# First output product between the last two units of the scan, its weight block split during the scan; the decays' maximum on ScalarE and the mask product on VectorE

## The diff under test

The mask product (`weigh`) moves from GpSimd to VectorE. VectorE's maximum (`bound`) goes; instead ScalarE adds the cumulated decay and cuts at zero (Relu, eight instructions, one for each head), and takes the exponential of all heads in one instruction. Block 0 is loaded at unit 0 of the last group, into the room of the column weights, and split in four parts in units 3 to 6; blocks 1, 2 and 3 follow at units 6 and 7. The pieces begin with (0, 0), (1, 0), (0, 1), (1, 1). Half of the first piece's product is put between units 7 and 8, and in the last group the turned rows come behind `close_unit`. The second gate block is loaded and split later, in the gate stage. `zlate` gets room of its own.

```diff
-        PIECES = [(t, x) for t in range(NY - 2) for x in range(2)] + [(t, x) for x in range(2) for t in (NY - 2, NY - 1)]
+        pair_of = lambda t: [(t, 0), (t + 1, 0), (t, 1), (t + 1, 1)]
+        PIECES = pair_of(0) + [(t, x) for t in (2, 3) for x in range(2)] + pair_of(NY - 2)
...
         def first_pieces(sp):
 
             sp.wait_ge(q["x_full"], NG * NU)
-            stored_y(sp, NY * (NG - 1) + 1)
+            stored_y(sp, 2 * NY - 1)
             load_piece(sp, 0)
             load_piece(sp, 1)
...
+        def out_half(pe, n, j):
+
+            t, x = PIECES[n]
+            r = YR[t]
+            pe.wait_ge(q["piece_low"], n + 1)
+            if t >= 2:
+                pe.wait_ge(q["out_added"], t - 1)
+            return three_passes(pe, bank[0:r, 2 * (t % 2) + j, :], yh[:, n % 2, :, 0:r], yl[:, n % 2, :, 0:r], 2 * x + j, x == 0, x == 1)
+
         def rest_tensor(pe, turn_y):
-            turn_y(NG * NY - 2)
...
             for n, (t, x) in enumerate(PIECES):
...
                 for j in range(2):
-                    if n == 0 and j == 1:
+                    if n == 0 and j == 0:
+                        continue
+                    if n == 1 and j == 0:
+                        turn_y(NG * NY - 2)
+                        pe.wait_ge(q["xt_ready"], NG * NU)
+                    if n == 1 and j == 1:
                         turn_y(NG * NY - 1)
+                        pe.wait_ge(q["yT_ready"], NG * NY)
+                    last = out_half(pe, n, j)
...
         # scalar, gate stage (vector alike): the second gate block
-            block_high(act, GATE0 + 1)
...
+                if u == 2:
+                    block_high(act, GATE0 + 1)
...
         # sync, in the units of the scan
+                    if g == NG - 1 and u == 0:
+                        sp.wait_ge(q["item_full"], column_items(NG * CF - 1))
+                        sp.wait_ge(q["conv_done"], NG * CF)
+                        load_block(0)
                     if g == NG - 1 and u == 7:
                         first_pieces(sp)
                         load_block(2)
+                        load_block(3)
...
                     if g == NG - 1 and u == NY:
                         sp.wait_ge(q["item_full"], len(ITEMS))
-                        for b in range(2):
-                            load_block(b)
+                        load_block(1)
...
         # gpsimd
-            def weigh(n):
...
         # scalar
             def decay(n):
                 g, u = divmod(n, NU)
                 r, w = rows(u), width(u)
-                act.wait_ge(q["max_ready"], n + 1)
+                act.wait_ge(mix_landed[n % 3], 16 * (n // 3 + 1))
                 for hh in range(HG):
                     v = mix[0:r, n % 3, hh * w:(hh + 1) * w]
-                    last = act.activation(v, v, ACT.Exp, scale=-1.0, bias=nac[0:r, u, g * HG + hh:g * HG + hh + 1])
-                last.then_inc(q["e_ready"], 1)
+                    last = act.activation(v, v, ACT.Relu, bias=pac[0:r, u, g * HG + hh:g * HG + hh + 1])
+                chain(last)
+                v = mix[0:r, n % 3, 0:HG * w]
+                act.activation(v, v, ACT.Exp, scale=-1.0).then_inc(q["e_ready"], 1)
...
+                    if g == NG - 1 and u == 7:
+                        piece_high(act, 0)
                     if u > SPARSE + 1:
                         take_y(g * NY + tile_of(u) - 2)
...
-                    if n == NG * NU - 1:
-
-                        piece_high(act, 0)
-                        block_high(act, 0)
+                    if g == NG - 1 and SPARSE <= u < SPARSE + PARTS:
+                        block_high(act, 0, [u - SPARSE])
+                    if g == NG - 1 and u == 7:
+                        block_high(act, 1)
+                        piece_high(act, 1)
...
         # vector
-            def bound(n):
+            def weigh(n):
...
-                dve.wait_ge(mix_landed[n % 3], 16 * (n // 3 + 1))
-                v = mix[0:r, n % 3, 0:HG * w].rearrange("p (h l) -> p h l", h=HG)
-                dve.tensor_tensor(v, v, bc(nac[0:r, u, g * HG:(g + 1) * HG], r, HG, w), ALU.max).then_inc(q["max_ready"], 1)
+                dve.wait_ge(q["e_ready"], n + 1)
+                dve.wait_ge(q["cbm_ready"], n + 1)
+                mv = mix[0:r, n % 3, 0:HG * w].rearrange("p (h l) -> p h l", h=HG)
+                dve.tensor_tensor(mv, mv, over(cbm[0:r, n % 2, 0:w], r, HG, w), ALU.mult).then_inc(q["m_ready"], 1)
...
-                    if u + 2 < NU:
-                        bound(n + 2)
+                    if u + 1 < NU:
+                        weigh(n + 1)
                     if g == NG - 1:
                         if u >= SPARSE:
                             take_rows(n)
                         add_state(n)
+                        if u == 7:
+                            piece_low(dve, 0)
...
                     if u >= SPARSE:
                         gate_rows(n)
+                    if g == NG - 1 and SPARSE <= u < SPARSE + PARTS:
+                        block_low(dve, 0, [u - SPARSE])
+                    if g == NG - 1 and u == 7:
+                        block_low(dve, 1)
+                        piece_low(dve, 1)
...
         # tensor
-                    if u > SPARSE + 1:
+                    if u > SPARSE + 1 and g < NG - 1:
                         turn_y(g * NY + tile_of(u) - 2)
                     close_unit(n0 + u)
+                    if u > SPARSE + 1 and g == NG - 1:
+                        turn_y(g * NY + tile_of(u) - 2)
+                    if u == NU - 2 and g == NG - 1:
+                        pe.wait_ge(q["item_taken"], len(ITEMS))
+                        out_half(pe, 0, 0)
```

More of the change, by code:

```diff
@@ L263, in trunk_kernel @@
         cbm = sb("cbm", [P, 2, P])
+        zlate = placed("zlate", sb.at, [P, 3, GW])
         uPH = sb("uPH", [P, KT, PACK], FR)
         uPL = sb("uPL", [P, KT, PACK], FR)
-        dtv, dta, ea, nac, dend, dec = (sb(n, [P, NU, NH]) for n in ("dtv", "dta", "ea", "nac", "dend", "dec"))
+        dtv, dta, ea, pac, dend, dec = (sb(n, [P, NU, NH]) for n in ("dtv", "dta", "ea", "pac", "dend", "dec"))
         vec = sb("vec", [P, 3, NH])
@@ L277, in trunk_kernel @@
         acT = placed("acT", XDT0, [P, TW])
-        zlate = placed("zlate", WX0 + 6 * 4 * KT * P, [P, 3, GW])
         sq = placed("sq", S1, [P, 3, TOK])
@@ L283, in trunk_kernel @@
         SLOTS = (8 * KT * TOK, 0, BLOCKB, WX0)
-        slot_of = [SLOTS[b % 4] if b < KV0 else SLOTS[(b - KV0 + 2) % 3] for b in range(BLOCKS)]
-        before = [-1] * 4 + [0, 1, 2, 4, 5] + [b - 3 for b in range(KV0 + 3, BLOCKS)]
+        slot_of = [SLOTS[(b - 1) % 4 if b < GATE0 else b % 4] if b < KV0 else SLOTS[(b - KV0 + 2) % 3] for b in range(BLOCKS)]
+        before = [-1] * 4 + [1, 2, 3, 4, 5] + [b - 3 for b in range(KV0 + 3, BLOCKS)]
         wr = [placed(f"wr{b}", slot_of[b], [P, KT, 512]) for b in range(BLOCKS)]
@@ L362, in trunk_kernel @@
             wxh_ready wxl_ready wz_landed wzh_ready wzl_ready item_full item_taken conv_done conv_ready
-            xpk_ready x_full xt_ready bc_full btok_ready cbm_ready xdt_ready max_ready e_ready m_ready xdtd_ready skip_ready
+            xpk_ready x_full xt_ready bc_full btok_ready cbm_ready xdt_ready  e_ready m_ready xdtd_ready skip_ready
             yo_done yd_full st_full faded hT_ready hS_ready hT_stored hS_stored h0_landed nw_landed taken gated ssy_ready msy_ready ry_ready yn_ready
@@ L597, in first_pieces, with first_row @@
             sp.wait_ge(q["x_full"], NG * NU)
-            stored_y(sp, NY * (NG - 1) + 1)
+            stored_y(sp, 2 * NY - 1)
             load_piece(sp, 0)
             load_piece(sp, 1)
-        def first_inputs(sp, load_block):
+        def first_row(sp):
             sp.wait_ge(q["skip_ready"], NG * NY)
@@ L605, in first_inputs @@
             sp.wait_ge(q["gated"], NG * NY)
-            load_block(3)
             load_row(sp, 0)
@@ L616, in rest_sync @@
                     load_row(sp, n // 2)
-            for b in (GATE0, GATE0 + 1):
-                load_block(b)
+            load_block(GATE0)
             sp.wait_ge(q["piece_done"], 2 * NY)
@@ L621, in rest_sync @@
             sp.dma_start(plew0[:, :, :], a["plew"][0]).then_inc(q["ple_landed"], 16)
+            load_block(GATE0 + 1)
             load_block(KV0)
-            used(sp, 3)
+            used(sp, 0)
             for j, n in enumerate(("k_norm_w", "a_q_norm_w")):
@@ L813, in turn @@
             last.then_inc(q["turn_full"], 1)
+        def out_half(pe, n, j):
[5 more added lines that the diff above has]
+            return three_passes(pe, bank[0:r, 2 * (t % 2) + j, :], yh[:, n % 2, :, 0:r], yl[:, n % 2, :, 0:r], 2 * x + j, x == 0, x == 1)
         def rest_tensor(pe, turn_y):
-            turn_y(NG * NY - 2)
-            pe.wait_ge(q["item_taken"], len(ITEMS))
             pe.wait_ge(q["btok_ready"], NG * NU)
-            pe.wait_ge(q["xt_ready"], NG * NU)
             pe.wait_ge(q["cbm_ready"], NG * NU)
```

(36 more changed lines are left out.)

## The program it belongs to

```python
acum = jnp.cumsum(dt * A.reshape(g, r), axis=2)
seg = acum[:, :, :, None] - acum[:, :, None, :]
decay_ls = jnp.exp(jnp.where(causal, seg, -jnp.inf))
xdt = x * dt[..., None]
cb = jnp.einsum('bclgn,bcsgn->bclsg', C, B)
y_diag = jnp.einsum('bclsgr,bcsgrp->bclgrp', cb[..., None] * decay_ls, xdt)
...
y = (y_diag + y_off) + xh * d_skip
y = y * silu(z)
yg = yg * lax.rsqrt(mean(yg * yg) + EPS)          # in each of 4 groups
return (yg * norm_w) @ out_w                       # then h = h + out, ple_add(h)
```

## The kernel as it stood

| | before |
|---|---|
| time, median of 3 | 1192.01 us (1189.01 to 1195.16) |
| profiled execution, its own time | 1198.99 us |
| its span, core 3 (slowest) | 1197.2 us, mean granted clock 0.951 |
| spans of the 8 cores | 1177.0 to 1197.2 us, clock 0.951 to 0.973 |
| TensorE matmul busy | 1143.8 us, 96% |
| VectorE busy | 724.6 us, 61% |
| ScalarE busy | 554.3 us, 46% |
| GpSimd busy | 240.9 us, 20% |
| DMA | 116.67 MB, mean 97 GB/s |

### One profiled run, no edit

The page is one execution under the profiler, slowest core; times in us unless marked ns, Lnnn a source line. Parts: engine busy times, 40 slices in busy tenths (PEclk is TensorE's granted clock), DMA queues, the critical chain, the costliest instruction groups (busy, mean ns, idle before and its releaser), DMA issues.

```text
span 1197.2 us, 16072 instructions; the slowest of 8 cores (1177.0 to 1197.2 us)
## 1 busy us (share of the span) xinstructions
PE 1143.8 (96%) x6090; PEld 921.4 (77%) x6090; DVE 724.6 (61%) x1148; ACT 554.3 (46%) x1166; POOL 240.9 (20%) x212
## 2 busy tenths in 40 slices
PE   7999999999998999999997999999999999989988
PEld 7899778997788877997774788886777666659754
DVE  6487368974689637886577511251454589967623
ACT  6254565435644356454474311152344557755522
POOL 0100365003650045400553000000002133300000
PEclk8999999999999999999885888999999999999999
DMA  8112141612416134150239412161224254570220
GB/s 237 66 48 65 40 74 39 178 36 49 78 36 168 36 50 78 41 145 2 65 69 270 136 53 88 54 225 67 102 88 127 96 200 161 190 255 27 65 75 19
DMA packets 63630, 116.67 MB, mean 97 GB/s; under 512 B 25562, under 2 KB 47522, under 8 KB 59458
## 3 DMA queue, kind: packets, MB, share of 16 engines
q1 hardware_dynamic: 63554, 115.65, 33.8%
HBM read 102.27 MB, written 13.36 MB: 97 GB/s over the span
## 4 chain that ended last, share of the span: by engine, by line
PE 51%; DVE 3%; issue 3%; ACT 1%; DMA 1%; POOL 1%; DVEq 0%; ACTq 0%; POOLq 0%
PE bank L565 12%; PE bank L566 11%; PE bank L567 11%; PE bank L854 2%; PE bank L966 1%; PE bank L2147 1%; PE bank L812 1%; PE bank L2157 1%; PE bank L2104 1%; PE bank L2105 1%; PE bank L2106 1%; PE bank L951 1%; PE bank L2081 1%; PE bank L2083 1%; PE bank L2082 1%
## 5 line engine op out<-in xcount | busy, mean ns | idle before, releaser
L2081 PE MATMUL bank<-uH,wxh 128*128 128x344 f32 x536 | 178.5, 333 | 10.5 <-DVE wxl L1750 7.4
L2083 PE MATMUL bank<-uH,wxl 128*128 128x344 f32 x536 | 173.9, 324 | 0.0
L2082 PE MATMUL bank<-uL,wxh 128*128 128x344 f32 x536 | 173.8, 324 | 0.0
L1504 POOL TENSOR_TENSOR mix<-mix,cbm 128x1024 f32<-128x1024 f32 (+2 forms) x36 | 62.5, 1737 | 327.5 <-ACT mix L1671 327.3
L2081 PEld LDWEIGHTS bank<-uH,wxh 128*128 128x128 f32 x536 | 103.1, 192 | 15.3 <-issue 9.3
L2082 PEld LDWEIGHTS bank<-uL,wxh 128*128 128x128 f32 x536 | 103.0, 192 | 0.8 <-issue 0.7
L2083 PEld LDWEIGHTS bank<-uH,wxl 128*128 128x128 f32 x536 | 103.0, 192 | 0.0
L1843 DVE SCALAR_TENSOR_TENSOR xbc<-raw,cw,xbc 128x1035 f32<-128x1035 f32 x72 | 93.5, 1298 | 2.6
L556 DVE SCALAR_TENSOR_TENSOR wl<-wr,gk,wh 128x512 fp32r<-128x512 f32 x120 | 81.1, 748 | 11.2 <-ACT wh L545 10.8
L565 PE MATMUL bank<-wh,yh 128*128 128x512 f32 (+1 forms) x192 | 80.5, 419 | 2.4 <-DVE wl L553 2.4
L565 PE MATMUL bank<-wh,uqH 128*40 128x512 f32 (+1 forms) x200 | 80.6, 403 | 1.2 <-DVE uqL L513 1.2
(11 more groups left out here) (309 smaller groups left out, 2590.5 us busy)
## 6 DMA issues: line engine op xcount, KB each, us to landing
wr<-in_wblk SPq DMA_DIRECT2D x21, 2048.0 KB, 10.7
wx<-in_win SPq DMA_DIRECT2D x24, 512.0 KB, 6.2
mix<-scratch_acum SPq DMA_DIRECT2D x20, 512.0 KB, 5.7
wz<-in_wz SPq DMA_DIRECT2D x4, 2048.0 KB, 12.4
scratch_yT<-yT SPq DMA_DIRECT2D x20, 256.0 KB, 5.9
yin<-scratch_yT SPq DMA_DIRECT2D x10, 512.0 KB, 4.0
h<-in_xr SPq DMA_DIRECT2D x5, 512.0 KB, 5.0
scratch_h<-h SPq DMA_DIRECT2D x5, 512.0 KB
```

Of the source, the lines that this page charges most:

```text
L1504: pool.tensor_tensor(mv, mv, over(cbm[0:r, n % 2, 0:w], r, HG, w), ALU.mult).then_inc(q["m_ready"], 1)
L2081: pe.matmul(to, wxh[:, n % 3, k, :], high, start=(k == 0), stop=False)
L2082: pe.matmul(to, wxh[:, n % 3, k, :], low, start=False, stop=False)
L2083: last = pe.matmul(to, wxl[:, n % 3, k, :], high, start=False, stop=(k == KT - 1))
```

## A guess before measuring

TensorE, busy for 96% of the span, was taken to bound the kernel. Gains of 2 + 6 us and about 1 us of slow clock made 9 us, less 1 us lost in earlier groups: 8 us, so 1184 us, between 1176 and 1193.

## Measured

The edit saved 1.4% of the run time.

| | before | changed |
|---|---|---|
| time, median | 1193.59 us (1189.01 to 1324.09) | 1175.50 us (1174.73 to 1193.77) |
| ratio to before | | 0.9859, 95% interval 0.9818 to 0.9900 |
| profiled execution, its own time | 1198.99 us | 1175.62 us |
| its span, slowest core | 1197.2 us (core 3) | 1173.8 us (core 2) |
| spans of the 8 cores | 1177.0 to 1197.2 us | 1164.2 to 1173.8 us |

Over cores 4 to 7 of before the mean span is 1180.1 us, over the 8 cores of the changed kernel 1168.8 us: 11.3 us, where the ratio of the times makes 16.8 us of 1192.01 us, with 11.9 to 21.7 us in its interval.

What follows compares the result with a forecast made beforehand.

Steps and rivals of the forecast that it cites:

- 1 us lost by the swap in the earlier groups: Earlier groups, where projections fill TensorE: ScalarE gets one more exponential, about 1 us, VectorE trades 1.21 for 1.2; 1 us lost.
- ScalarE's longer decays hold up the evacuation of PSUM: Strongest rival: ScalarE and VectorE block in unit 7 and delay PSUM evacuation 0.4 us a unit; 1198 us; slower 0.09.
- The pieces land at 634, the half starts at 637, and 9 us are gained: End of the last group's scan: one 2 MB block ahead of the pieces, not two, lets the product start earlier; 9 us.
- A half product between units 7 and 8: Last group's scan: 24 matmuls, about 8 us, ahead of unit 8; fifteen halves left near 649, before sixteen at 651.4.
- 1 us of slow clock no longer paid: Behind the end of the last group's scan: about 1 us of slow TensorE clock saved, counted within the 9 us.

## Looking back

### Why the prediction was too cautious: the gain came through TensorE's clock, and the engine swap was part of it

**The main cause.** The change gained 11 to 12 us, and all of it is time that TensorE had lost to a lower clock. Cut TensorE's span into idle time, work at full speed, and what the lower granted clock adds to its busy time: the idle time is 54.7 us before and 54.8 us after (mean of the cores), the work 1097 and 1098 us, and the clock's cost 28.2 us before and 16.0 us after. It isn't a matter of the one profiled execution: over all cores of 23 executions of before the mean granted clock was 0.971, over those of three of the changed kernel 0.983, with spans of 1179.8 and 1168.4 us.

At the end of the last group's scan, from the state product of unit 6 (the seventh of nine units) to the last output matmul, the clock's cost fell from 10.0 to 3.0 us at equal idle time (13.0 and 13.5 us). Before, TensorE stood still four times there, for 2.4 to 4.4 us, and worked in between at half its clock; in the changed kernel it stands still once for 7.0 to 9.4 us and once for 1.5 us. The eight kernels that were measured line up with this: with four such waits the clock cost 10.0 and 10.6 us, with two, of 1.8 to 8.2 us, 6.2 and 7.2 us, and with one of 5.9 us or more beside one of 1.5 us 3.0 to 5.5 us, even where the long one took up to 17.9 us. That the number of waits is the cause is argued from this order; no run changed it alone.

Two parts of the change are needed together. With the engine swap alone (maximum and one exponential on ScalarE, mask product on VectorE) the kernel takes 0.9949 of before (0.9933 to 0.9966): the clock's cost is 24.2 us. With everything but the swap it takes 0.9986 (0.9974 to 0.9998), next to nothing: the clock's cost is 25.1 us, and TensorE is idle 2.4 us longer than before. With everything but the early load and split of block 0 it takes 0.9980 (0.9964 to 0.9996), a smaller gain than that of the swap alone: the clock's cost falls to 17.1 us, but the wait for the pieces grows to 16 us in the mean, and idle time with it, from 54.7 to 63.1 us. Part of that last loss may be the order of the products, as the half product stood ahead of unit 8 in that run too. Only both together reach 0.986 to 0.993, as the changed kernel (0.9859, interval 0.9818 to 0.9900; 0.990 against the 19 executions of before) and three variants of it did. Whether the swap and the early block would be enough without the rest (the new order of the pieces, the second gate block moved behind) was not tried.

**The forecast.** 1184 us, 1176 to 1193, with faster by over 0.5% the likeliest. Measured were 1175.5 us in the median, half a microsecond below the range. The direction held, and the 8 us forecast were about half of the gain by the ratio (16.8 us, 11.9 to 21.7) and some 70% of it by the spans and the longer row of executions (11 to 12 us). That the number came so near is in part luck: one term had the wrong sign and the gain came by another way than forecast, as told next.

**"1 us lost by the swap in the earlier groups": this step failed.** It counted what ScalarE gets on top, one exponential of about 1 us a unit (measured: 1.06 us, and 26 us more busy time, 580.0 us against 554.3 us), and set VectorE's exchange of 1.21 us for 1.2 us as nothing. All six kernels with the swap reached the last group's unit 6 at 609.5 to 611.4 us, the two without it at 615.2 us: some 4 to 5 us gained where 1 us lost was forecast. It was not idle time: TensorE was idle 22.5 to 23.4 us up to there in all eight kernels. The clock's cost was 8.5 to 10.5 us with the swap and 13.6 and 14.3 us without it. How the swap spares the clock stays open; 1.0 to 1.7 us of the difference are there before the first group's first state product (131.2 us without the swap, 129.5 to 130.2 us with it).

The step also left out what GpSimd's product does to VectorE beside it. In the listing of VectorE's instructions between 130 and 610 us, the columns busy us, mean ns and idle before, the kernel before (core 5) has

```profile
L1907 DVE TENSOR_TENSOR y<-y,zs 128x512 f32<-128x512 f32 (+1 forms) x20 | 28.9, 1447 | 0.7
...
L1905 DVE TENSOR_TENSOR y<-y,xt 128x512 f32<-128x512 f32 x16 | 15.4, 963 | 0.3
```

and the changed kernel (core 2), with the same two operations,

```profile
L1909 DVE TENSOR_TENSOR y<-y,zs 128x512 f32<-128x512 f32 (+1 forms) x20 | 13.8, 692 | 0.7
...
L1907 DVE TENSOR_TENSOR y<-y,xt 128x512 f32<-128x512 f32 x16 | 11.0, 685 | 1.6 <-POOL xt L1539 1.6
```

The gate product takes 1447 ns in the mean before and 692 ns after. One such pair before: GpSimd's mask product runs from 611.07 for 2.81 us, and VectorE's sum of 0.68 us, begun at 611.58, takes 2.85 us. Where VectorE's instruction began first it took its 0.68 us, though GpSimd's began before it ended. GpSimd's product of 128x512 for the state, which stayed there, stretches it too, to 1.41 us. VectorE's busy time fell from 724.6 to 693.3 us over the kernel. The Trainium skill, page "SBUF — State Buffer", section "Who interferes with whom", says that a VectorE instruction with two SBUF inputs contends with a GpSimd instruction that reads SBUF; the trace agrees, 0.69 us against up to 2.85 us. Where VectorE is what TensorE waits for, this counts: in the kernel with everything but the swap TensorE waited 6.6 us for the state of unit 6, with the swap 1.5 us. In the earlier groups it made no idle time of TensorE's, as said above.

**"ScalarE's longer decays hold up the evacuation of PSUM" (the way to 1198 us): not seen.** TensorE's waits for ScalarE's evacuation fell, from 2.1 us in 4 to 0.5 us in 1 before 550 us (cores 5 and 2; at most 0.9 us in five cores of the changed kernel).

**"The pieces land at 634, the half starts at 637, and 9 us are gained": the times were nearly right, the cause was half told.** Counted from unit 6's state product (622.3 us in the core that was read) the forecast was 11.7 and 14.7 us; the changed kernel took the piece at 14.9 us and started the half at 16.9 us (core 2). Two errors met there. The queue was priced too low: with one block of 2 MB ahead the piece was forecast 5.7 us behind its issue and taken 11.8 us behind it. And the issue came sooner than before, 3.1 us behind unit 6 in place of 7.8 us, which the forecast did not count. The kernel without the swap has that same queue and yet gains nothing in this stretch (169.2 us from unit 6 to the last output matmul, before 167.7, changed 162.1). There unit 7 comes 14.0 us behind unit 6, for 6.4 us with the swap, and the pieces are issued 8.7 us behind it, for 3.1 us: issuing waits for unit 8's transposes, and these for the engines' chains. The gain of the stretch was 5.6 us, where 9 us were forecast.

**"A half product between units 7 and 8": no gain of its own.** With the half moved behind unit 8 and nothing else undone the kernel took 1176.8 us, against 1175.5 us with it between the units (0.9901 of before, 0.9881 to 0.9921), and 162.5 us in this stretch. TensorE waits 9.0 us for the piece behind unit 7, and unit 8 can be made in that time as well as behind the half. Nor did the place of the turned rows matter: with them back ahead of the unit's products, unit 7 ended 4 us later and the product began no later (161.9 us in the stretch, 1176.9 us in all).

**"1 us of slow clock no longer paid": this term was sized far too low.** It was 7 us in this stretch and 12 us over the kernel, the whole gain, while the product placed in TensorE's idle time, which was to bring most of it, left the idle time as it was. Between 620 and 650 us the granted clock was 0.61 before and 0.83 after (cores 5 and 2) with about the same idle time, 10.5 and 9.0 us.

**Given back.** Behind the scan TensorE waits 3.1 us for the third piece, which before found no wait in this stretch: its load is issued only behind the store of the last turned rows, at 656.21 us. With the first pieces issued ahead of block 1 this wait was 3.5 us; no run took it away.

### What to carry to other kernels

Read TensorE's idle time and its clock apart. Here idle time did not change and the clock alone made the gain, and a change that gathered several short waits into one came with the cheaper clock. Before two engines' work is exchanged one for one, look at what each of them does to its neighbour: read the same VectorE instruction's shortest and longest time, and if it varies by four, find what runs on GpSimd in the long ones. Price an earlier load by two dates, when it can be issued and how many bytes are queued ahead of it; a change that moved only one of them was worth next to nothing here. And where an engine waited 9 us for one input, the order of what else it did there was worth nothing.

### What the runs showed of the hardware

- A VectorE sum of two SBUF tensors of 128x512, 0.68 us alone, took up to 2.85 us when a GpSimd product of 128x1024 (2.81 us) was already running, with one of 128x512 behind it; a product of the same size took 1.41 us beside a GpSimd product of 128x512.
- A read of 0.4 MB issued behind weight blocks of 2 MB on the same queue was taken 20.2 us after its issue with two blocks ahead of it, and 11.8 us with one; with none the two reads landed after 5.1 and 5.3 us (one core of each kernel). The Trainium skill, page "DMA: Bandwidth & Descriptors", section "Queues, rings and completion order", says that descriptors are consumed in ring order on each DMA engine; the three runs agree with that.
- TensorE's granted clock was 0.50 of full speed (1.2 GHz of 2.4 GHz) between 620 and 635 us in core 5 of before, where it was busy for 10.8 of 15 us around waits of 4.4 and 3.0 us, and 1.00 from 650 to 720 us. In core 2 of the changed kernel it fell to 0.50 within the wait from 622.0 to 631.0 us and was back at 1.00 by 636 us, 5 us into the product. A matmul of 128x512 came every 0.43 us at the one level and every 0.23 us at the other.
